# First GLU tiles computed in the last mixer tiles, with the router's weights fetched by GpSimd

## What was changed

Of GLU tiles 0 and 1, the products over `z` tiles 0 to 11 move into and right behind the last three mixer tiles, and the identity products there are gone. Tile 13 of the mixer takes the first half of both tiles' values (16 products), tile 14 six of tile 0's gates; 26 more stand around the last transpose of the mixer, and the 16 over `z` tiles 12 to 15 stay in the GLU stage. These two tiles have PSUM banks 0 to 3 to themselves. ScalarE asks for the value unit at the start of mixer tile 12 instead of near its end, does the first two `gelu` in mixer tile 12 and the third in tile 15. The router's weights and biases are fetched on GpSimd's queue behind the first norm, and no longer on SyncE's between two GLU requests.

```diff
+        def glu_bank(m, j, half):
+            return bank[m + 2 * half] if isinstance(m, int) and m < 2 else bank[2 * (j % 2) + half]
@@ sync
             sp.wait_ge(s_z, KT)
             for i in range(2):
                 sp.dma_start(in_slot(2 + i), w_glu[:, 1 + 8 * i]).then_inc(ring[2 + i], 16)
-            sp.dma_start(w_router[:, :, 0:EG], a["moe_w_coarse"].rearrange("a (k p) e -> p (a k) e", p=P)
-                         ).then_inc(s_router, 16)
-            sp.dma_start(w_router[:, :, EG:], a["moe_w_fine"].rearrange("a (k p) e -> p (a k) e", p=P)
-                         ).then_inc(s_router, 16)
-            sp.dma_start(b_router[:, 0:EG], a["moe_b_coarse"].to_broadcast((P, EG))).then_inc(s_router, 16)
-            sp.dma_start(b_router[:, EG:], a["moe_b_fine"].to_broadcast((P, E))).then_inc(s_router, 16)
@@ gpsimd
             pool.wait_ge(s_kz, 16 * 2)
+            pool.wait_ge(s_hev, KT)
+            pool.dma_start(w_router[:, :, 0:EG], a["moe_w_coarse"].rearrange("a (k p) e -> p (a k) e", p=P)
+                           ).then_inc(s_router, 16)
+            pool.dma_start(w_router[:, :, EG:], a["moe_w_fine"].rearrange("a (k p) e -> p (a k) e", p=P)
+                           ).then_inc(s_router, 16)
+            pool.dma_start(b_router[:, 0:EG], a["moe_b_coarse"].to_broadcast((P, EG))).then_inc(s_router, 16)
+            pool.dma_start(b_router[:, EG:], a["moe_b_fine"].to_broadcast((P, E))).then_inc(s_router, 16)
@@ scalar, tiles
+                    if last and j == 0:
+                        act.wait_ge(s_u, KT - 2)
+                        act.dma_start(in_slot(0), w_glu[:, 0]).then_inc(ring[0], 16)
                     if not (isinstance(m, int) and m == 0):
                         y_copy(m - 1, j + 3)
@@
                     if last and j == 0:
-                        for i in range(2):
-                            act.dma_start(in_slot(i), w_glu[:, 8 * i]).then_inc(ring[i], 16)
-                    if last and j == 3:
-
+                        act.dma_start(in_slot(1), w_glu[:, 8]).then_inc(ring[1], 16)
                         gelu(0)
                         gelu(1)
+                    if last and j == 3:
+                        gelu(2)
                     y_out(m)
@@ scalar, behind the tiles
             y_copy(KT - 1, KT - 1)
-            gelu(2)
             gelu(3)
@@ tensor
+            def glu_part(m, half, k):
+                if k == 0:
+                    pe.wait_ge(ring[half], (BEFORE[half] - 4 + 1) * 16)
+                if k % 4 == 0:
+                    pe.wait_ge(s_gelu, k // 4 + 1)
+                return pe.matmul(glu_bank(m, m, half)[:, 0:N], in_slot(half)[:, k, P * m:P * m + P], zT[:, k, :],
+                                 start=(k == 0), stop=(k == KT - 1))
@@ tensor, tiles
                     if last_it and j >= 1:
                         for k in range(KT):
-                            if k >= 2:
-                                keep_clock(2)
+                            if j == 1:
+                                glu_part(k % 2, 0, k // 2)
+                            if j == 2 and k < 6:
+                                pe.wait_ge(s_kev, KT)
+                                glu_part(0, 1, k)
                             between(k)
@@
             runs(pe, 4, tiles, 1)
+            pe.wait_ge(s_sev, KT)
+            glu_part(0, 1, 6)
+            glu_part(0, 1, 7)
             y_transpose(KT - 1)
+            for k in range(8):
+                glu_part(1, 1, k)
+            for m in range(2):
+                for half in range(2):
+                    for k in range(8, 12):
+                        glu_part(m, half, k)
@@ tensor, glu_tiles
-                    first = isinstance(m, int) and m == 0
-
-                    parts = [(0, 0, 12), (1, 0, 12), (0, 12, KT), (1, 12, KT)] if first else [(0, 0, KT), (1, 0, KT)]
-                    for half, k0, k1 in parts:
-                        if k0 == 0:
+                    if isinstance(m, int) and m < 2:
+                        for half in range(2):
+                            for k in range(12, KT):
+                                last = glu_part(m, half, k)
+                    else:
+                        for half in range(2):
                             pe.wait_ge(ring[s2 + half], (it + (BEFORE[s2] - 4 + 1)) * 16)
-                        for k in range(k0, k1):
-                            if first and half == 0 and k % 4 == 0:
-                                pe.wait_ge(s_gelu, k // 4 + 1)
-                            last = pe.matmul(bank[2 * (j % 2) + half][:, 0:N],
-                                             in_slot(s2 + half)[:, k, P * (j % 2):P * (j % 2) + P], zT[:, k, :],
-                                             start=(k == 0), stop=(k == KT - 1))
+                            if isinstance(m, int) and m == 2 and half == 1:
+                                pe.wait_ge(s_new, 2)
+                            for k in range(KT):
+                                last = pe.matmul(glu_bank(m, j, half)[:, 0:N],
+                                                 in_slot(s2 + half)[:, k, P * (j % 2):P * (j % 2) + P], zT[:, k, :],
+                                                 start=(k == 0), stop=(k == KT - 1))
                     last.then_inc(s_glu, 1)
```

More of the change, by code:

```diff
@@ L719, in glu_tiles @@
                     need(act, s_gl, m - 1)
-                    act.activation(gate_s[j % 2], bank[2 * (j % 2) + 1][:, 0:N], ACT.Sigmoid).then_inc(s_sig, 1)
+                    act.activation(gate_s[j % 2], glu_bank(m, j, 1)[:, 0:N], ACT.Sigmoid).then_inc(s_sig, 1)
                     if isinstance(m, int) and m == 0:
@@ L1499, in glu_tiles @@
                     need(dve, s_new, m)
-                    dve.tensor_tensor(value_s, bank[2 * (j % 2)][:, 0:N], gate_s[j % 2], MUL).then_inc(s_gl, 1)
+                    dve.tensor_tensor(value_s, glu_bank(m, j, 0)[:, 0:N], gate_s[j % 2], MUL).then_inc(s_gl, 1)
                     dve.wait_ge(s_gl, m + 1)
```

## The computation

```python
def s5_mixer(h, w_in, ..., w_glu):
    u = (h @ w_in)                     # then a diagonal scan over time, in groups of 16 channels
    ...
    y = y + d_skip * u
    z = jax.nn.gelu(y.reshape(bsz, t_len, MIX_WIDTH))
    vg = z @ w_glu                     # 2048 -> 4096: values, then gates
    out = vg[..., :D_MODEL] * jax.nn.sigmoid(vg[..., D_MODEL:])
    return out

h = h + s5_mixer(rms_norm(h, norm_mix), ...)
h = h + hier_moe(rms_norm(h, norm_ffn), w_coarse, b_coarse, w_fine, b_fine, w_gate, w_up, w_down)
return rms_norm(h, norm_final)[:, N_META:]   # the router of hier_moe: xt @ w_coarse, xt @ w_fine
```

## Baseline

| | before |
|---|---|
| time, median of 3 runs | 1504.59 us (1501.55 to 1506.58) |
| the profiled execution | 1504.07 us, span 1502.3 us |
| PE busy | 1424.3 us, 95% of the span |
| DMA, mean over the span | 319 GB/s |
| 200 to 250 us (mixer): PE, DVE, ACT, POOL busy | 50.00, 46.06, 19.66, 16.74 us |
| 250 to 300 us: PE, DVE, ACT, POOL busy | 47.80, 19.49, 16.39, 8.37 us |
| 60 to 80 us: PE busy, granted TensorE clock | 16.39 of 20 us, 0.91 |
| 236 to 650 us: granted TensorE clock | 1.00 |
| 600 to 650 us (experts): PE busy, DMA | 49.98 us, 426 GB/s |

### Profiler output for the unedited kernel

How to read it: one execution, slowest core, us unless ns; L and a number is a source line. 1 busy time by engine, 2 the same in 40 slices (tenths; PEclk the granted TensorE clock), 3 DMA queues, 4 the chain that set the end, 5 groups by cost and what they waited for, 6 DMA issues and landing times.

```text
span 1502.3 us, 20293 instructions
## 1 busy us (share of the span) xinstructions
PE 1424.3 (95%) x8065; PEld 873.2 (58%) x8065; DVE 435.7 (29%) x819; ACT 227.8 (15%) x502; POOL 87.2 (6%) x172
## 2 busy tenths in 40 slices
PE   4899999999999999999999999999999999997995
PEld 3688888888888854544544445445445444453442
DVE  5978999110000221211211112112112111121112
ACT  4534443200000100000000000000000000000003
POOL 3123332200000000000000000000000000000000
PEclk9999999999999999999999999999999999999998
DMA  8159798558633458999999999999999999999893
GB/s 233 31 138 181 147 197 182 134 158 341 216 114 119 207 209 344 427 425 425 425 429 424 424 430 424 425 428 425 425 428 425 429 424 425 429 425 422 357 418 107
DMA packets 140743, 479.85 MB, mean 319 GB/s; under 512 B 49328, under 2 KB 104672, under 8 KB 107264
## 3 DMA queue, kind: packets, MB, share of 16 engines
q1 hardware_dynamic: 118768, 451.63, 76.6%
q10 hardware_dynamic: 17472, 17.93, 3.8%
q0 software_dynamic: 4448, 9.56, 3.4%
HBM read 471.48 MB, written 7.59 MB: 319 GB/s over the span
## 4 chain that ended last, share of the span: by engine, by line
PE 65%; DMA 27%; DVE 3%; SPq 2%; issue 1%; ACT 1%; DVEq 0%; POOLq 0%; POOL 0%; ACTq 0%
DMA arena<-in_moe_w_down 24%; PE bank L1093 19%; PE bank L1119 14%; PE bank L1006 13%; PE bank L823 7%; PE bank L1049 2%; PE bank L1064 2%; PE bank L935 2%; PE bank L895 1%; DVE arena L1226 1%; PE bank L833 1%; PE bank L1172 1%; DMA arena<-in_s_w_in 1%; PE bank L904 1%; DMA arena<-in_x 1%
## 5 line engine op out<-in xcount | busy, mean ns | idle before, releaser
L1093 PE MATMUL bank<-arena 128*64 128x512 f32 x2048 | 448.1, 595 | 10.3 <-issue 8.7
L1093 PEld LDWEIGHTS bank<-arena 128*64 128x64 f32 x2048 | 148.4, 137 | 294.7 <-issue 292.8
L1119 PE MATMUL bank<-arena 128*64 128x512 f32 x960 | 209.3, 594 | 17.2 <-DMA arena<-in_moe_w_down 17.1
L1006 PE MATMUL bank<-arena 128*128 128x256 f32 x1024 | 224.6, 380 | 0.0
L1630 DVE TENSOR_TENSOR arena<-arena,bank 128x512 f32<-128x512 f32 x120 | 82.6, 688 | 446.2 <-PE bank L1064 446.2
L1006 PEld LDWEIGHTS bank<-arena 128*128 128x128 f32 x1024 | 193.4, 190 | 25.7
L1119 PEld LDWEIGHTS bank<-arena 128*64 128x64 f32 x960 | 70.4, 137 | 145.6 <-issue 145.4
L823 PE MATMUL bank<-arena 128*128 128x272 f32 x512 | 148.3, 412 | 2.8 <-DVE arena L1346 1.6
L1049 PE MATMUL bank<-arena 128*128 128x128 f32 x1024 | 119.7, 275 | 0.0
L1049 PEld LDWEIGHTS bank<-arena 128*128 128x128 f32 x1024 | 116.9, 192 | 0.8 <-issue 0.8
L1064 PE MATMUL bank<-arena 128*128 128x256 f32 x480 | 115.9, 392 | 0.0
(11 more groups left out here) (193 smaller groups left out, 845.3 us busy)
## 6 DMA issues: line engine op xcount, KB each, us to landing
arena<-in_moe_w_gate SPq DMA_DIRECT2D x64, 2048.0 KB, 18.9
arena<-in_moe_w_up SPq DMA_DIRECT2D x64, 2048.0 KB, 23.4
arena<-in_moe_w_down SPq DMA_DIRECT2D x64, 2048.0 KB, 26.0
arena<-in_s_w_glu SPq DMA_DIRECT2D x14, 2048.0 KB, 13.4
arena<-in_s_w_in ACTq DMA_DIRECT2D x6, 2048.0 KB, 10.0
arena<-k_dram POOLq DMA_DIRECT2D x128, 64.0 KB, 4.1
arena<-in_s_w_in SPq DMA_DIRECT2D x2, 2048.0 KB, 11.5
arena<-in_s_w_glu ACTq DMA_DIRECT2D x2, 2048.0 KB, 14.3
```

The source lines that it names most:

```text
L1006: last = pe.matmul(bank[2 * (j % 2) + half][:, 0:N], in_slot(s2 + half)[:, k, P * (j % 2):P * (j % 2) + P], zT[:, k, :], start=(k == 0), s ...
L1093: last = pe.matmul(bank[j % 2][SL * i:SL * i + SL, :], xg[:, KT // 2 * half + k, SL * (j % 2):SL * (j % 2) + SL], gu_slot((2 * g + i) % 8) ...
L1119: last = pe.matmul(bank[4 + c % 2][SL * i:SL * i + SL, :], hid[i][:, f, :], dn_slot(u % 8)[:, f % 2, 512 * c:512 * c + 512], start=(f == 0 ...
```

## Measured

Change in run time: -1.3%.

| | before | changed |
|---|---|---|
| time, median of 4 runs each | 1504.56 us (1501.55 to 1506.58) | 1484.74 us (1482.37 to 1487.11) |
| ratio, 95% interval | | 0.9869 [0.9849, 0.9889] |
| span of the profiled execution | 1502.3 us | 1481.7 us |

What follows compares the result with a forecast made beforehand. TensorE was taken as the bound where the change acts, part of its work filler. At most 22 us could go, some came back, GLU tile 2 would start 17 us sooner, giving 1487.5 us, range 1482 to 1496.

Steps and rivals of the forecast that it cites:

- Filler that goes, GLU records that stay: Last three mixer tiles: 168 identity-product records, about 18 us, go; 128 GLU records of tiles 0 and 1, 27.8 us, stay.
- The waits that come up in mixer tiles 14 and 15: In mixer tiles 14 and 15 products run out and TensorE waits for the scan's chain, 3 to 4 us.
- The gelu pair ahead of a copy: The first gelu pair now stands ahead of a copy that TensorE needs, costing about 1 us.
- z and its gelu behind the last transpose: Behind the last mixer transpose, z and its gelu need some 9 us, covered by 24 products, 10.4 us.
- The router's weights: Before GLU tile 2, a 1.7 us gap goes, where VectorE got the router's weights only at 310.96 us.
- the requests cost GpSimd nothing: In the first stage GpSimd has over 40 us without work, so its requests should cost nothing there.
- The next GLU weights: For the GLU stage, the next units are asked for some 6 us sooner and should land in time.
- The clock as the way to the other side: Gaps in mixer tiles 14 and 15 lower TensorE's clock; 58 products take twice as long, 25 us lost; slower: chance 0.04.
- The gain should last whole to the end: GLU stage is TensorE's without gaps, experts start where it ends, so the 17 us gain lasts whole to the end.

## Afterwards

### Why the time came out in the range, and where the sum was wrong

The forecast was 1487.5 us, with 17 us won by the start of GLU tile 2 and carried to the end; measured were 1484.74 us, 19.8 less than before. The direction held, and so did the main mechanism, GLU products that run while z is not yet complete. That the time came out near the forecast was luck, as two errors cancelled: the mixer's tail gave 12.5 us instead of 17, and about 6 us came from a place that the forecast did not look at. All times of single instructions below are from one profiled execution of each kernel.

**Main cause.** TensorE now does GLU products where it ran identity products and waited. Of the 128 records of GLU tiles 0 and 1, 80 ran behind the last mixer transpose, from 280.92 to 298.2 us, with no gap, and the last z and its `gelu`, done at 289.85 us, came in time for them; before, all 128 stood behind the last mixer transpose. That took the way from the end of mixer tile 11 to GLU tile 2 from 78.4 to 65.9 us. It needed both parts of the change. With the router's fetches alone moved, the way was 76.6 us; with the GLU products alone moved, 78.9 us (and the kernel took 1499.53 us against 1506.63 beside it), because TensorE then waited 12.01 us for the router's weights, which SyncE could request only behind the last z.

**Filler that goes, GLU records that stay (18 against 27.8 us).** The count held: 168 fewer records in the program, and 0.218 us per GLU record behind the last transpose, where the forecast had 0.217. By the forecast's own price, 168 records of 0.115 us are 19.3 us and not 18, so this term was 1.3 us too small. And filler that goes is worth little by itself: without it, and nothing else changed, the way was 1.5 us shorter (and the kernel took 1494.58 us against 1506.63, with one stall instead of the two told below), since the last z came hardly sooner and TensorE waited 2.73 us for the router's weights.

**The waits that come up in mixer tiles 14 and 15 (forecast 3 to 4 us).** This is the term of the sum that was mis-sized. They were 1.62, 0.59 and 5.68 us, 7.9 in all, and the clock went down over the largest and cost another 1.8 us (1.93 and 2.08 us for products that take 1.08 and 1.13 at the full clock). The forecast named the scan's chain, but no fetch in it. The last mixer product needs the block of scan coefficients of mixer tile 15, which goes from TensorE over ScalarE and SyncE to DRAM and comes back by GpSimd: its eight requests took GpSimd from 269.12 to 273.3 us, and the last landed at 276.87. Before, GpSimd made the same requests from 271.64 to 275.8 us:

```profile
271.64 4.18 POOL L525 DMA_DIRECT2D arena<-k_dram  x8 [2.47 <-DMA arena<-k_dram]
```

With the 3.6 us that the last one took to land in the changed kernel, the data came near 279.4 us, an estimate. The filler until 281.2 us hid that, and a row with no idle time in front of it says nothing of when its data came. The row to read was that of the fetch, not that of the product. With the measured waits and clock the forecast's sum gives 22 - 0.4 - 7.9 - 1.8 = 11.9 us, against 12.5 measured.

**The gelu pair ahead of a copy (forecast 1 us).** It cost 0.38 us, the one wait at 248.65 us, and not as forecast: TensorE waited there for the `gelu` itself, which its own first GLU products need, and for no copy behind it.

**z and its gelu behind the last transpose (forecast 9 us, covered by 10.4 us of products).** Held: the transpose started at 280.64 us and the last `gelu` ended at 289.85, 9.2 us, inside the 80 records. 24 products from 280.92 us on reach to 291.3.

**The router's weights (forecast 1.7 us).** Taken by itself the term was right, 1.8 us. As a part of this change it says far too little: the other part moved the need for these weights 12 us forward, so that leaving the fetches where they were cost the whole gain of the tail. The forecast took it as one term among others. That the requests cost GpSimd nothing held: they were out by 37.1 us, and its next work came 31.56 us later.

**The next GLU weights (asked for some 6 us sooner, forecast in time).** They were asked for at 288.78 us instead of 290.84, only 2.1 us sooner, since the last z came hardly sooner; and 1.9 us of that lie ahead of the changed work. In time held, with little to spare: no wait in the changed kernel, 0.20 and 0.41 us in the two variants with small products put into tile 15, where the last z came later.

**The clock as the way to the other side (25 us, chance 0.04).** The clock did go to 0.50, but for some 7 us only, and was back at 1.00 by 282 us once GLU products ran without gaps. The price was 1.8 us. The 58 products of this forecast were a miscount as well: of the 64, tile 13 takes 16 and tile 14 six, so 42 stand behind the wait in tile 15, and all of them at half the clock would have cost 18.2 us, not 25.

**The gain should last whole to the end.** It did, and the profile shows 6.1 us more. Of them 5.8 are in stalls at a branch at the end of the experts' loop: two stalls of 3.5 and 5.2 us before, one of 2.9 us after. They go with how TensorE's program is written, and not with when the GLU products run. The kernel before with its filler written as 42 records instead of 168, with the same time in the mixer's tail, also has one stall of 3.2 us, and is 6.2 us faster (1497.54 against 1503.79 us, ratio 0.9959 [0.9945, 0.9972]). With the GLU products early and the router's fetches late the way to GLU tile 2 was 78.9 us, as long as before, and there was one stall; with the fetches early and the products late it was 76.6 us, and there were two. The profile calls the stall "issue", and an instruction queue moves 0.57 MB in 35 packets in the kernel before, 16 KB each. The Trainium skill says, in "Runtime: NRT & Kernel Launch", section "Instruction fetch mechanics", that an engine's program is fetched in blocks of 16 KiB in sequence, and that a taken branch to a block not at hand has to wait for a DMA. With that the traces agree: the stall stands right at the branch, a packet of that size starts within 0.8 us of its beginning in all eight kernels, after none from 765 us on, and the next one follows 5.7 to 6.3 us later. In the kernel before TensorE did a single record in between, and its second stall ended 1.5 us after that next packet; with one stall TensorE worked through it, as if more of the program behind the branch had stood in the first block. That the place of the branch's target in its block decides is argued from this; no run moved the target alone. The simple form of it, that the number of records decides, was tried and fell: the changed kernel padded to the old 8065 records kept one stall, of 3.5 us.

**Left open.** The remaining 1.9 us between the profiled spans lie ahead of the changed work on TensorE, in the load of x (11.65 against 10.68 us) and a wait for `w_in` (1.2 against 0.2 us); the seven other profiles have the end of mixer tile 11 between 232.2 and 233.7 us and only that of before at 235.0, and no run here tells chance from cause. The router's fetches alone gave 5.8 us by the timed runs (ratio 0.996 [0.9944, 0.9976]) and 2.7 us by the profile; the difference is not explained.

### What to carry to other kernels

Filler that keeps an engine busy hides every wait behind it: before counting it as free time, read for each product after it when its data landed, over all queues. When work is moved forward, look at everything that its consumers wait for, since a fetch that costs 2 us in the old order can cost the whole gain of the move in the new one. And a difference of some us far from the edit may be a stall at a branch in the engine's program; compare the "issue" rows there before explaining it by the change.

### What the runs showed of the hardware

The same fetch of the router's coarse weights, 32 KB in runs of 16 bytes, kept SyncE's queue 7.37 us and GpSimd's 1.19 us; the fine weights, 256 KB in runs of 128 bytes, 5.67 and 1.16 us. The rows of the kernel before:

```profile
292.73 7.37 SPq L387 DMA_DIRECT2D arena<-in_moe_w_coarse  x1
300.14 5.67 SPq L389 DMA_DIRECT2D arena<-in_moe_w_fine  x1
```

From request to landing it was 13.9 and 8.5 us there, and 4.4 us for each on GpSimd's queue. The profile page's count of packets under 512 bytes fell from 49328 to 44992, while GpSimd's queue gained 192. The Trainium skill says in "DMA: Bandwidth & Descriptors", section "Issuing engine by pattern", that the queues of SyncE and ScalarE are generally faster; for these many short runs the measurement is the other way round and decides, with the reserve that on SyncE they were asked for behind 4 MB of GLU weights, and on GpSimd in the first stage.

A stall at a taken branch cost TensorE 2.9 to 3.5 us in the six kernels with one, and 7.8 and 8.7 us in the two kernels with two, each time with the weights coming at 422 to 426 GB/s. In the experts' loop before, five packets of 16 KB came on q8 between 640 and 760 us, about the time of one round of four experts, and none from there to the branch at 1357 us: the later rounds ran without a fetch of instructions.

TensorE's granted clock stood at 0.98 to 1.00 up to 274 us, in the first 2.8 us of the hole in mixer tile 15, and was 0.50 in the next window of 2 us. In three variants with nearly the same rows it was already going down between 266 and 272 us, after the 1.62 us gap at 266 us, so the same gaps do not bring it down at the same moment.
